# Second network of a two-network kernel: context stream first, then the x stream, with the last attention in step with its queries and its output layer

## The edit

In the second network the weights of the context's own products in layer 0 (`wab`, `w1`, `w3`, `w2`) are used twice, once for each stream, with 256 columns each. The order becomes: projections of both streams; the context's heads; `wab0` and the feed-forward network of the context, with the heads of `x` (`d1`, `n1`) as side chains; then `wab1` and the feed-forward network of `x`. `early` and `rest` begin a projection of both streams with the half whose norm is there, into half a PSUM bank. In layer 1 keys and values come first, each tile of queries hands its four heads to the side chains, and the output layer runs by pairs of input blocks (`kout`, eight sums held in four banks) as pairs of heads end. The conversions to high and low (`pair`, `pair2`) go by blocks; feed-forward second products wait for hidden blocks one by one (`each`). Products of 256 columns in rows have two parts between which chains are woven where they had one, those of 512 four where they had two. Ropes are put by a counter of blocks and not by a chain. The bias is loaded by head. The context is loaded earlier, into the place of `F4`, and its norm stands ahead of the first network's final norm. In the first network the `yml` and `mg` conversions go by blocks as well.

```diff
+    def block(self, g, t, i, after=None, side=None):
+        n = T if side is not None else g.n
+        parts = (4 if n == 512 else 2) if g.form == "rows" else 1
...
+        for part in range(parts):
+            self.put("lin", g.name, t, i, part, parts, side, cost=cost)
...
+            self.weave()
+    def early(self, tiles):
+        for g, t in tiles:
+            self.begin(g, t)
+            self.put("tile", (g.name, t))
+            for i in g.items(t):
+                if g.form == "rows":
+                    self.block(g, t, i, None, 0)
+                elif i % 4 < 2:
+                    self.block(g, t, i)
+    def until(self, done, fill=False):
+        while not all(x in self.ready for x in done):
+            if not self.weave() and not (fill and self.fill()):
+                self.clock = max(self.clock, min([c.at for c in self.live] or [0.0])) + 0.01
...
 def second_order(p):
...
-    for l in range(2):
-        n, x0 = (512, 256) if l == 0 else (256, 0)
...
-            p.drain(4, True, ("wab", 0))
...
-            p.put("pair2", "ab")
...
-            p.lin_all(Stage("wab", "rows", "res", io["w_out_ab"], 8, 0, D, "HP", ready=[("lo", "ab")], n=512, li=(0, 0)),
-                      both)
...
-        swiglu_order(p, f"g{l}", io["ffn_w1_2"][l], io["ffn_w3_2"][l], f"ffn_w2_2_{l}", 2816, "HP", ("HD",), dict(norm=f"x{l}.1"),
-                     "res2", n=n, after=after)
...
+    p.until([("ab0", j) for j in (2, 3, 0)], True)
+    p.put("tile", ("wab0", 0), 2)
+    p.until([("ab0", 1)])
+    p.lanes, p.bgc = 2, BG
+    p.ppc, p.ptc, p.tmpc = (20, 21), (20, 21), (0, 1)
+    for i in range(4):
+        p.head(f"d1.{i}", 512, members=2, sub=True, kind="diff", part=1, i=i)
+    for hd in range(8):
+        p.head(f"n1.{hd}", 512, bias=True, kind="near", part=1, hd=hd)
+    p.norm("c0.1", src="CTX", tmp="G01", gn=(0, 1, 1), dst="HP", n0=0, of="wab0")
+    p.lin_all(Stage("wab0", "rows", "res", io["w_out_ab"], 8, 0, D, "HP", norm="ab0", gate=(0, 0, 1)), p.follow("c0.1"))
+    p.gap(2.0)
+    p.root("c0.1")
+    p.gap(5.0)
+    p.apply("c0.1")
+    p.gap(3.0)
...
+    swiglu_order(p, "g0c", io["ffn_w1_2"][0], io["ffn_w3_2"][0], "ffn_w2_2_0", 2816, "HP", ("HC",), dict(norm="c0.1"), "res",
+                 hooks={"end": heads_done}, after=p.follow("c1.0"), gate=(0, 1, 1))
...
+    wab = Stage("wab1", "rows", "res", io["w_out_ab"], 8, 0, D, "HP", norm="ab1", gate=(0, 0, 0))
...
+    swiglu_order(p, "g0x", io["ffn_w1_2"][0], io["ffn_w3_2"][0], "ffn_w2_2_0", 2816, "HP", ("HD0", "HD1"), dict(norm="x0.1"), "res",
+                 after=p.follow("x1.0"), gate=(0, 1, 0))
...
+    first = [(cv, 0), (ck, 0), (ck, 1)]
+    p.root("x1.0")
+    p.early(first[0:2])
+    p.apply("x1.0")
+    p.early(first[2:3])
+    p.rest(first)
...
+    for t in range(4):
+        p.lin(cq, t)
...
+        for hd in range(4 * t, 4 * t + 4):
+            p.head(f"c.{hd}", 512, bias=True, kind="swa", hd=hd)
+    p.lanes = 5
...
+    for j in range(4):
...
+        p.until([("co", j)], True)
+        p.put("tile", ("wc", j))
+        for i in range(8):
+            p.put("kout", "wc", j, i, cost=0.72)
```

More of the change, by code:

```diff
@@ L293, in lin @@
             tile.end = (g.name, i)
[L294 to L297, removed]
-            if g.evac in ("conv_ml", "silu", "gate"):
[L299 to L309, removed]
+    def block(self, g, t, i, after=None, side=None):
+        n = T if side is not None else g.n
+        parts = (4 if n == 512 else 2) if g.form == "rows" else 1
+        if not side:
+            self.bank((g.name, i), None, side == 0)
+            if g.evac in ("conv_ml", "silu", "gate"):
+                self.tmp.take(("tmp", g.name, i), self.tmpg)
+        cost = 0.357 * n / 256 * (2 if g.form in ("diag", "dtok") else g.kb) / parts
+        for part in range(parts):
+            self.put("lin", g.name, t, i, part, parts, side, cost=cost)
+            if part == parts - 1 and side != 0:
+                self.soon()
+                if side == 1:
+                    self.banks.let((g.name, i))
+                if g.evac in ("conv_rg", "conv_ml"):
+                    self.late += [[1, ("cva", g.name, i)], [2, ("cvd", g.name, i)]]
+                if g.evac == "branch" and g.more["br"] == 2:
+                    self.late += [[1, ("mga", g.more["l"], i)], [2, ("mgd", g.more["l"], i)]]
+                if after is not None:
+                    after(i)
+            self.weave()
@@ new lines, in early, with rest @@
+    def early(self, tiles):
+        for g, t in tiles:
+            self.begin(g, t)
+            self.put("tile", (g.name, t))
+            for i in g.items(t):
+                if g.form == "rows":
+                    self.block(g, t, i, None, 0)
+                elif i % 4 < 2:
+                    self.block(g, t, i)
+    def rest(self, tiles, after=None):
+        for g, t in tiles:
+            for i in g.items(t):
+                if g.form == "rows":
+                    self.block(g, t, i, after, 1)
+                elif i % 4 >= 2:
+                    self.block(g, t, i)
@@ L412, in chain @@
         def chain():
[L413 to L417, removed]
+            if spec["kind"] == "near" and bias:
+                hd = spec["hd"]
+                while hd > 1 and f"n1.{hd - 2}" not in self.scored:
+                    yield 0.5
+                t = self.add_tile(("bias", hd), self.io["bias"][hd], 1, 512, split=False, slot=10 + hd % 2,
+                                  after=() if hd > 1 else [("ps", "v", f"d0.{i}") for i in range(4)] + [("ps", "v", f"n0.{i}") for i in range(8)])
+                t.end = ("s", name, 1, 0)
+                self.put("loads", ("bias", hd))
             self.pt.take(("pt", name), self.ptc, True)
@@ L422, in chain @@
                     self.put("s", name, qb, m, cost=2 * u if spec["kind"] == "mem" else u + 0.43 * bias)
+                    if qb == qbs - 1 and m == members - 1:
+                        self.scored.add(name)
                     yield 1.5
@@ L467, in chain, with halves @@
             self.banks.let(("rope", name))
-            yield 0.0
-        self.side.append(Chain(chain()))
+        self.late += [[1, first], [2, then]]
+    def halves(self, name, blocks, need):
+        def chain():
+            for i in blocks:
+                while not all(x in self.ready for x in need(i)):
+                    yield 0.5
+                self.put("h2a", name, i)
+                yield 0.8
+                self.put("h2d", name, i)
+                if i % 2:
+                    self.ready.add((name, i // 2))
+        self.live.append(Chain(chain()))
     def weave(self):
@@ L529, in splits_ahead @@
             at[(kind, *args)] = pos
+        elif kind == "mga" and args[1] == 7:
+            at["pair", f"mg{args[0]}"] = pos
         elif kind == "up":
@@ L712, in first_order, with yml_chain @@
             p.put("region")
+def yml_chain(p, l):
+    for hd in range(4):
+        while hd not in p.ml_done:
+            yield 0.5
+        p.put("yml", l, hd)
+        yield 1.0
 def ml_chain(p, l, hd):
@@ L729, in ml_chain, with swiglu_order @@
         yield waits[step]
-def swiglu_order(p, name, w1, w3, w2, f, src, hids, ready, evac, n=T, hooks={}, after=None):
+    p.ml_done.add(hd)
+def swiglu_order(p, name, w1, w3, w2, f, src, hids, ready, evac, n=T, hooks={}, after=None, **more):
     fb = f // 128
@@ L750, in swiglu_order @@
             p.lin_all(second.pop())
-        second.append(Stage(f"{name}c{i}", "rows", evac, p.io[f"{w2}.{i}"], nfb, 0, D, hid, ready=[("hid_lo", s3.name, nfb - 1)], n=n))
+        second.append(Stage(f"{name}c{i}", "rows", evac, p.io[f"{w2}.{i}"], nfb, 0, D, hid, each=s3.name, n=n, **more))
     if "end" in hooks:
@@ L825, in second_order, with L @@
-    wide = tuple(range(10, 18)), (10, 11, 12, 13)
+    p.tmpg = (10, 11, 12, 13)
+    p.put("gains", 0, 0)
+    p.put("gains", 0, 1)
+    p.squares("c0.0", 0, 4)
+    p.squares("c0.0", 4, 8)
+    p.sums("c0.0", 0, 8)
+    p.root("c0.0")
     p.squares("final1", 0, 4)
+    p.modulate()
+    p.modulate()
+    p.apply("c0.0")
     p.squares("final1", 4, 8)
     p.sums("final1", 0, 8)
+    w = io["w_in_ab"]
+    def L(name, form, evac, c0, **more):
+        return Stage(name, form, evac, w, 8, c0, 512, "HP", n=512, norm="x0.0", norms=("c0.0", "x0.0"), at=(0, T), **more)
@@ L829, in second_order @@
+    bq, bk = L("bq", "rows", "f32", 512, dst="G1"), L("bk", "rows", "f32", 2048, dst="G3")
+    aq, ak = L("aq", "rows", "f32", 0, dst="G0"), L("ak", "rows", "f32", 1024, dst="G2")
+    bv, av = (L(n, "tok", "gtok", c, tbs=(0, 1, 2, 3), dst=d) for n, c, d in (("bv", 2560, 5), ("av", 1536, 4)))
+    first = [(bv, 0), (bq, 0), (bq, 1)]
+    p.early(first[0:1])
     p.root("final1")
-    p.put("second")
-    p.modulate()
-    p.squares("c0.0", 0, 8)
     p.apply("final1")
-    p.modulate()
-    p.sums("c0.0", 0, 8)
@@ new lines, in second_order @@
+    p.modulate()
+    p.turn_one()
+    p.rest(first[1:3] + first[0:1])
```

(147 more changed lines are left out.)

439 lines of the change are left out of this document (222 added, 217 removed).

## The computation

```python
for layer in range(DEPTH):
    ctx_out = layer < DEPTH - 1
    h_x = modulate(rmsnorm(x, norm_g[layer, 0]), mod_x[0], mod_x[1])
    h_c = modulate(rmsnorm(ctx, norm_g[layer, 0]), mod_c[0], mod_c[1])
    if layer % 2 == 0:   # diff (4 heads) + neighbourhood (8 heads); x sees ctx and x, ctx sees ctx alone
        o_x, o_c = mixer_ab(h_x, h_c, w_in_ab, w_out_ab, ...)
    else:                # 16 heads of window attention with sinks, keys of ctx and x
        o_x, o_c = mixer_c(h_x, h_c, w_in_c, w_out_c, ...)
    x = x + mod_x[2] * o_x
    h_x = modulate(rmsnorm(x, norm_g[layer, 1]), mod_x[3], mod_x[4])
    x = x + mod_x[5] * ((silu(h_x @ w1) * (h_x @ w3)) @ w2)        # hidden 2816
    if ctx_out:
        ctx = ctx + mod_c[2] * o_c
        h_c = modulate(rmsnorm(ctx, norm_g[layer, 1]), mod_c[3], mod_c[4])
        ctx = ctx + mod_c[5] * ((silu(h_c @ w1) * (h_c @ w3)) @ w2)
return rmsnorm(x, final_g)
```

## Where the time went without the edit

| | |
|---|---|
| median of 3 runs | 3823.12 us (3815.15 to 3832.1) |
| the profiled execution's own time, its span | 3832.01 us, 3830.2 us |
| TensorE matmul busy | 3465.1 us (90%) |
| VectorE busy | 2317.3 us (61%) |
| ScalarE busy | 1753.0 us (46%) |
| mean granted TensorE clock | 0.926 of full speed |
| chain that ended last | PE 79%, DVE 11%, ACT 6%, issue 2%, DMA 2% |
| read from HBM | 679.91 MB, 178 GB/s over the span |

### Its profile

The page is one execution under the profiler, slowest core; times in us unless marked ns, Lnnn a source line. Parts: engine busy times, 40 slices in busy tenths (PEclk is TensorE's granted clock), DMA queues, the critical chain, the costliest instruction groups (busy, mean ns, idle before and its releaser), DMA issues.

```text
span 3830.2 us, 52467 instructions
## 1 busy us (share of the span) xinstructions
PE 3465.1 (90%) x22609; PEld 3068.5 (80%) x22609; DVE 2317.3 (61%) x2917; ACT 1753.0 (46%) x2004; POOL 0.2 (0%) x4
## 2 busy tenths in 40 slices
PE   6979979989699799999999999989787999978798
PEld 6968879989688789999999999777345777774698
DVE  6756645567566467787787787754544333355454
ACT  4453334444534256666676666522343222234443
POOL 0000000000000000000000000000000000000000
PEclk9989989999799879999999999999678999998899
DMA  6423455544234488888898898631312222220253
GB/s 236 158 85 115 150 196 179 172 159 144 99 101 153 164 313 320 324 328 311 319 346 313 317 348 310 254 120 56 131 44 77 88 88 88 88 88 1 69 185 111
DMA packets 96319, 684.44 MB, mean 179 GB/s; under 512 B 10961, under 2 KB 12625, under 8 KB 14289
## 3 DMA queue, kind: packets, MB, share of 16 engines
q1 hardware_dynamic: 96080, 681.00, 49.3%
HBM read 679.91 MB, written 1.05 MB: 178 GB/s over the span
## 4 chain that ended last, share of the span: by engine, by line
PE 79%; DVE 11%; ACT 6%; issue 2%; DMA 2%; SPq 0%; DVEq 0%; ACTq 0%
PE PS L1114 14%; PE PS L1115 14%; PE PS L1116 14%; PE PS L1071 6%; PE PS L1073 6%; PE PS L1072 6%; DVE WL L1759 3%; PE PS L1350 3%; PE PS L1349 3%; PE PS L1348 3%; ACT WH L1412 2%; PE PS L1193 2%; PE PS L1164 2%; PE PS L1317 1%; PE PS L1127 1%
## 5 line engine op out<-in xcount | busy, mean ns | idle before, releaser
L1759 DVE TENSOR_TENSOR WL<-RAW,WH 128x2048 fp32r<-128x2048 f32 (+2 forms) x387 | 873.7, 2259 | 656.7 <-ACT WH L1412 656.3
L1412 ACT ACTIVATE WH<-RAW 128x2048 fp32r<-128x2048 f32 (+2 forms) x387 | 728.2, 1883 | 324.2 <-PE PS L1116 240.6
L1114 PE MATMUL PS<-PH,WH 128*128 128x256 f32 x2464 | 724.4, 294 | 55.8 <-DVE PL L2082 11.0
L1115 PE MATMUL PS<-PL,WH 128*128 128x256 f32 x2464 | 708.5, 288 | 0.0
L1116 PE MATMUL PS<-PH,WL 128*128 128x256 f32 x2464 | 707.9, 287 | 0.0
L1759 DVE TENSOR_TENSOR WL<-F,WH 128x2048 fp32r<-128x2048 f32 x212 | 485.8, 2293 | 127.2 <-ACT WH L1412 127.2
L1114 PEld LDWEIGHTS PS<-PH,WH 128*128 128x128 f32 x2464 | 483.8, 196 | 64.5 <-issue 33.9
L1071 PE MATMUL PS<-WH,PH 128*128 128x256 f32 x1792 | 523.3, 292 | 0.9 <-ACT PL L1653 0.9
L1073 PE MATMUL PS<-WH,PL 128*128 128x256 f32 x1792 | 510.8, 285 | 0.0
L1072 PE MATMUL PS<-WL,PH 128*128 128x256 f32 x1792 | 510.2, 285 | 0.0
L1115 PEld LDWEIGHTS PS<-PL,WH 128*128 128x128 f32 x2464 | 483.8, 196 | 1.6
(11 more groups left out here) (343 smaller groups left out, 4765.3 us busy)
## 6 DMA issues: line engine op xcount, KB each, us to landing
F<-in_moe_w SPq DMA_DIRECT2D x210, 1024.0 KB, 5.1
RAW<-in_moe_w SPq DMA_DIRECT2D x126, 1024.0 KB, 5.0
RAW<-in_ffn_w SPq DMA_DIRECT2D x100, 1024.0 KB, 4.8
RAW<-in_w_in SPq DMA_DIRECT2D x64, 1024.0 KB, 4.9
RAW<-in_ada_w SPq DMA_DIRECT2D x29, 1024.0 KB, 5.9
F<-in_ada_w SPq DMA_DIRECT2D x19, 1024.0 KB, 12.1
RAW<-in_w_kv SPq DMA_DIRECT2D x16, 1024.0 KB, 4.8
RAW<-in_w_in_ab SPq DMA_DIRECT2D x12, 1024.0 KB, 5.1
```

The lines of the kernel that those rows point to most:

```text
L1114: T_.matmul(out, lh, rh, start=first, stop=False)
L1115: T_.matmul(out, lh, rl, start=False, stop=False)
L1412: S.activation(mem["WH"][:, t.s % NHL, 0:m], v.raws[t.slot][:, 0:m], ACT.Copy).then_inc(*ac.done("w_hi", t.s))
L1759: V.tensor_tensor(mem["WL"][:, t.s % NHL, 0:m], v.raws[t.slot][:, 0:m], mem["WH"][:, t.s % NHL, 0:m].bitcast(F32), sub).then_inc(*dv.done( ...
```

## Expected

TensorE was taken to bound the second network, but chains of short steps over three engines where heads drain alone. 3823 - 65 - 25 - 25 - 10 + 12 + 8 = 3718 us, 3655 to 3795 us in 8 of 10 cases.

## Measured

About level: a run takes 0.43% less time than it did.

| | before | after |
|---|---|---|
| median | 3827.97 us (12 runs) | 3807.31 us (12 runs) |
| ratio, 95% interval | | 0.9957 [0.9938, 0.9977] |
| profiled span | 3830.2 us | 3798.4 us |
| TensorE busy, mean granted clock | 3465.1 us, 0.926 | 3430.0 us, 0.938 |
| read from HBM | 679.91 MB | 718.71 MB |

The kernel became 0.4% faster, 20.7 us between the medians where 105 us were forecast. The two traces are of executions of 3832.01 and 3800.25 us, 31.8 us apart, so what they show between them is 11 us more than the medians do.

What follows compares the result with a forecast made beforehand.

Steps and rivals of the forecast that it cites:

- The attention heads of x, laid beside the context's products: Second network, layer 0: heads of x beside the context's products win about 65 us of 88 us.
- The way to the other side: Context stream: late head step holds up a split, TensorE stands; about 3860 us; slower by over 0.5%: chance 0.08.
- Conversions by block in both networks: Both networks: conversions by blocks give about 10 us, an estimate from the smaller waits.
- The lost width: Output product and feed-forward network: two 256-column matmuls for each of 1776 wide ones cost 12 us more.
- The 12 and 8 us: Second network, added costs: 12 us for narrower matmuls, 8 us for waits where heads and splits meet.
- 37 more splits: Tiles split again on VectorE at 2.29 us each, 85 us, claimed to be off the path.
- The norms: Second network: three whole norms make TensorE wait 43.6 us; early halves and fillers hide about 25 us.
- Layer 1: Heads at clock 0.69: starting them inside the queries, output layer by pairs of heads, gives perhaps 25 us.

## Looking back

### Why the prediction was wrong

It forecast 3718 us, 105 us less than before; the kernel after took 3807.31 us, 20.7 us less. The direction was right, the size was not.

**Main cause.** The attention heads of x, laid beside the context's products (its output layer and feed-forward network), were put down for 65 us and brought none. With the same heads run alone, two at a time, ahead of the context's products, heads and products took 141 + 238 = 379 us; woven together they took 380 us, and the kernel's time was the same (0.9946 of before against 0.9957). The cause of over half of that miss is the place of the heads' steps in TensorE's in-order queue. The plan put the transposes of the probabilities 1.5 us of its own clock after the normalisation that they need. On the engines that step came later, since VectorE and ScalarE do it in one order with weight splits and table loads, and the products behind the transpose stood with it: 39.1 us of waits at the transposes, and a mean clock of 0.90 where the context's products alone had 0.96. Moving the transposes to 4.0 us, one number, took 36 us out of the stretch (380 to 344 us) and brought the kernel to 0.986 of before. Replacing the Silu beside the heads by a copy, so that ScalarE no longer changed tables for it, took 17 us out. With both changes the stretch was 335 us.

The step that failed was to count the time lost while the heads run alone (88 of 200 us) as time that comes back once products stand beside them. TensorE's low busy share in a drained stage says that there is room, not that a plan will use it: heads have to be placed so that the product work between two of their steps outlasts the step on the other engines. The term was also sized from a stage that held more than heads. In layer 0's heads stage of the kernel before, 2660 to 2898 us, TensorE stood for 51 us, and 34 us of that went to products of the modulations (their rows copied by VectorE, their weights from HBM) and to the conversion ahead of the output layer; 17 us went to steps of the heads:

```profile
L1181 PE MATMUL PS<-CST,HX 128*128 128x128 f32 x132 | 30.5, 364 | 11.1 <-DVE HX L1954 7.9 <-DVE HX L1959 3.2
L1140 PE MATMUL PS<-RAW,C 128*32 128x256 f32 x256 | 24.4, 535 | 9.8 <-DMA RAW<-in_ada_w 9.8
L1148 PE MATMUL PS<-CST,MROW 128*128 128x2 f32 x72 | 14.0, 316 | 17.2 <-DVE MROW L1923 17.2
L1114 PE MATMUL PS<-HPH,WH 128*128 128x512 f32 x7 | 3.3, 466 | 7.0 <-DVE HPL L2092 7.0
```

With the later transposes the weave won 379 - 344 = 35 us of the 65; what holds the rest back stays open.

The way to the other side that the prediction named, a late head step that holds up a weight split so that TensorE stands, was half right. In one stop that the trace after shows step by step, a head's Exp and two table loads held up a split, and the split held up the head's normalisation; but TensorE stood at the head's transpose, and nowhere in that stretch for a weight. It ate the gain of this part instead of turning the result.

**The first network.** Conversions by block in both networks were put down for 10 us. The diff's cut of each 256-column block into two parts, with chains woven between, got no term. That cut alone, in the first network alone, gave 3802.76 us against 3824.59 us, 22 us (ratio 0.9943, 0.9922 to 0.9964), as much as the whole change. With the conversions by block beside it the median was 3791.86 us (0.9925, 0.9897 to 0.9953); the intervals overlap, so what the conversions are worth is not shown. In the traces the second network's new order was a loss: 1384.7 us after, 1373.6 us before, and 1372.8 and 1364.0 us with the old order behind a changed first network. This rests on one trace of each kernel: five traces with the same first network have its end at 2413.7, 2429.0, 2429.0, 2431.2 and 2435.3 us, so one trace's stage time can be some 10 us off either way, and the ratios of the kernels with the new and the old order (0.9957 and 0.9925) have intervals that overlap. The loss lies in layer 0, 905 us before and 940 us after; layer 1 with the end of the kernel went from 468 to 444 us.

**The lost width.** Twelve microseconds were added for two 256-column matmuls in place of one with 512, by 0.1205 us each. That figure came from a stretch with stops, and with 16 longer matmuls of a norm (391 ns) among the 942. Where TensorE never stands, the kernel after starts 429 of them in 50 us, 0.1166 us each, and two cost 0.233 us against 0.234 us before. At that rate the width costs nothing:

```profile
3250.00:3300.00 50.00, 50.00 (x429) 50.00 (x428) 27.70 (x29) 20.62 (x19) 0.00 (x0) 1.00 0.53 188
```

Two streams did cost something in another way. The two products and norms one after the other took 238 us for the context alone, and 52 + 190 = 242 us for x, 480 us against 464 us for both together before. TensorE stood as long in both (28 and 27 us), so the 16 us are busy time, 452 us against 437 us, and not stops; about 50 more small matmuls of norms and modulations are in it, and the rest is not explained. The 12 and 8 us that the prediction added for lost width and for waits were together near this.

**The splits.** That 37 more splits of 2.29 us (85 us of VectorE) would be off the path held where products run alone: the 190 us of x's feed-forward network had TensorE busy for 188.69 us, with VectorE at 104.05 us. Beside the heads it did not hold in the stop that was followed, whose chain ran through a split.

**The norms.** 25 us were expected from half-started projections. Waits for the norms' low halves fell from 43.6 to 12.8 us, while waits for the squares rose from 5.1 to 19.9 us: 16 us net.

**Layer 1.** 25 us were expected from heads within the queries and an output layer by pairs of heads. From its first projection to the end of its output layer, layer 1 went from 247 to 227 us. This term was about right in size. The clock of 0.69 that it was read from was that of 30 us near the start of a stretch of 164 us, whose mean clock was 0.90.

### What to carry to other kernels

When chains of short steps are woven into a busy in-order queue, plan the distance between a step and its consumer from the latency under the load of the new place, not from that of a quiet stage; read the waits at the consumers first, and try a longer distance before judging the weave. Before a stage's lost time is put down as a gain, look whose waits it holds. Where chains wait for a slot between long blocks of matmuls, try smaller blocks. To price a narrower matmul, take the rate from a stretch where TensorE never stands. Where stages are compared by one trace each, look at a stage that nothing changed to see how far two traces differ.

### What the runs showed of the hardware

A stop costs more than its length. In the kernel after, TensorE stood 4.11 us at a transpose. Over the stop the granted clock was still full; once TensorE ran again it was 0.50 of full speed, the 1.2 GHz level, for over 11 us of unbroken work, and then full again (the stop, two stretches behind it, and one a little later):

```profile
2829.90:2834.30 4.40, 0.32 (x3) 0.11 (x1) 3.38 (x5) 0.91 (x1) 0.00 (x0) 1.00 0.11 15
2836.90:2843.50 6.60, 6.60 (x24) 4.87 (x23) 1.60 (x4) 1.83 (x4) 0.00 (x0) 0.50 0.15 60
2843.50:2848.00 4.50, 4.50 (x22) 4.50 (x23) 3.47 (x7) 1.35 (x2) 0.00 (x0) 0.50 0.03 5
2854.00:2857.00 3.00, 3.00 (x28) 3.00 (x27) 2.63 (x2) 1.62 (x2) 0.00 (x0) 1.00 0.00 0
```

The stop before it, 4.43 us for a row of the modulations, was followed by only 3.1 us at 0.50, so the price of a stop is not read from its length. As an estimate, the stretch of the woven heads lost 380 x 0.10 = 38 us to the clock, and 344 x 0.05 = 17 us with the later transposes. These 21 us, and 16.8 us less of waiting at the transposes, come to 38 us, near the 36 us by which the stretch shrank. The Trainium skill, "TensorE: Matmul & The Clock Gate", section "HAM oscillation — how this bites in real kernels", describes a clock that goes to and fro with idle gaps; the rows above agree.

A change of ScalarE's table takes 1283 ns in every trace here. At the one followed here nothing stands idle around it: the instruction ahead ends at 2825.22 us, the load starts at 2825.24 us and lasts 1.28 us, and the activation starts at 2826.53 us:

```profile
2825.03 0.19 ACT L1746 ACTIVATION_READ_ACCUMULATOR TMP<-PS,SM 128x1 f32 x1
```

The Trainium skill, "ScalarE: Activation LUTs", section "What ACT_TABLE_LOAD costs", states the same 1283 ns and a drain of about 1380 ns beside it. The load agrees; a drain of that size is not seen at this one, where 0.02 us lie ahead of the load and 0.01 us behind it. What a table change costs the kernel hangs on what waits behind it: with 27 loads fewer, 35 us less of ScalarE, the stretch of the woven heads took 17 us less.
